# Finishing four tiles of the feed-forward output four blocks ahead of the others, with the embedding gate's scales on GpSimd and the last tile's stores made separate

**Profile.** The page is one execution under the profiler, slowest core; times in us unless marked ns, Lnnn a source line. Parts: engine busy times, 40 slices in busy tenths (PEclk is TensorE's granted clock), DMA queues, the critical chain, the costliest instruction groups (busy, mean ns, idle before and its releaser), DMA issues.

```text
span 2172.4 us, 25390 instructions; the slowest of 8 cores (2158.4 to 2172.4 us)
## 1 busy us (share of the span) xinstructions
PE 2011.7 (93%) x9936; PEld 924.9 (43%) x9936; DVE 594.9 (27%) x926; ACT 472.0 (22%) x981; POOL 99.3 (5%) x139
## 2 busy tenths in 40 slices
PE   2898999999999999999899999999999999996694
PEld 1343444444444444444344444444444444443341
DVE  3553666533221122117201100111000101125335
ACT  2462444300111111116300010000000101124443
POOL 0000111100000000000000000000000000000000
PEclk8998999999999999999999999999999999998897
DMA  8145131644435443748654344344435344546043
GB/s 205 59 121 94 17 62 16 102 73 73 79 67 88 70 76 59 155 78 228 145 93 75 71 83 100 63 76 77 78 59 98 68 80 85 104 115 140 0 88 155
DMA packets 49746, 194.18 MB, mean 89 GB/s; under 512 B 3259, under 2 KB 4667, under 8 KB 43612
## 3 DMA queue, kind: packets, MB, share of 16 engines
q0 software_dynamic: 38640, 137.44, 36.6%
q1 hardware_dynamic: 10988, 55.13, 7.5%
HBM read 313.20 MB, written 16.78 MB: 152 GB/s over the span
## 4 chain that ended last, share of the span: by engine, by line
PE 86%; DMA 5%; DVE 4%; ACT 3%; issue 2%; SPq 0%; DVEq 0%; ACTq 0%; POOL 0%; POOLq 0%
PE bank L367 84%; ACT arena L355 3%; DVE arena L358 2%; DMA arena<-w_v 1%; DMA arena<-xp 1%; DMA arena<-w_ffu 1%; PE bank L375 1%; DVE arena L361 1%; DMA arena<-w_mix 1%; DVE arena L507 1%; DVE arena L421 0%; DMA out<-arena 0%; SPq L388 0%; DVE arena L1161 0%; DVEq L157 0%
## 5 line engine op out<-in xcount | busy, mean ns | idle before, releaser
L367 PE MATMUL bank<-arena 128*128 128x512 bf16 (+4 forms) x9280 | 1972.7, 374 | 55.4 <-DVE arena L358 25.0
L367 PEld LDWEIGHTS bank<-arena 128*128 128x128 bf16 (+2 forms) x9280 | 882.5, 99 | 1119.7 <-issue 113.1
L358 DVE TENSOR_TENSOR arena<-bank,arena 128x512 f32<-128x512 f32 (+4 forms) x432 | 313.8, 739 | 1387.5 <-PE bank L367 1224.2
L355 ACT ACTIVATE arena<-bank 128x512 f32<-128x512 f32 (+7 forms) x400 | 222.3, 563 | 1553.3 <-PE bank L367 1129.5
L355 ACT ACTIVATE arena<-arena 128x1 f32<-128x1 f32 (+4 forms) x392 | 214.7, 562 | 72.7 <-DVE arena L1337 15.1
L375 PE MATMUL bank<-arena 128*128 128x128 bf16 x656 | 53.1, 233 | 75.3 <-DVE arena L421 41.3
L361 DVE SCALAR_TENSOR_TENSOR arena<-arena 128x512 f32<-128x512 f32 (+3 forms) x73 | 84.0, 1151 | 14.7 <-DMA out<-arena 7.0
L375 PEld LDWEIGHTS bank<-arena 128*128 128x128 bf16 x656 | 44.3, 105 | 97.3 <-issue 89.2
L358 DVE TENSOR_TENSOR arena<-arena 128x512 f32<-128x512 f32 (+2 forms) x112 | 62.5, 564 | 9.4 <-ACT arena L355 5.3
L343 POOL DMA_DIRECT2D arena<-w_ffu x44 | 31.4, 713 | 617.0 <-PE bank L367 535.3
L361 DVE SCALAR_TENSOR_TENSOR arena<-bank,arena 128x256 bf16<-128x256 f32 (+1 forms) x56 | 31.9, 570 | 45.8 <-ACT arena L355 25.4
(11 more groups left out here) (26 smaller groups left out, 58.8 us busy)
## 6 DMA issues: line engine op xcount, KB each, us to landing
arena<-w_ffu POOLq DMA_DIRECT2D x44, 1024.0 KB, 8.1
arena<-w_gate POOLq DMA_DIRECT2D x16, 1536.0 KB, 12.5
arena<-w_fd POOLq DMA_DIRECT2D x16, 1408.0 KB, 10.0
arena<-x SPq DMA_DIRECT2D x16, 1024.0 KB, 6.7
arena<-w_conv POOLq DMA_DIRECT2D x8, 1536.0 KB, 12.8
arena<-xp SPq DMA_DIRECT2D x8, 1024.0 KB, 7.1
arena<-w_mix POOLq DMA_DIRECT2D x4, 2048.0 KB, 16.2
x1s<-arena SPq DMA_DIRECT2D x8, 1024.0 KB, 11.2
```

Of the source, the lines that this page charges most:

```text
L355: P.emit("act", lambda e: e.activation(out=out, in_=in_, func=func, **kw), reads=reads, writes=writes, partw=partw)
L358: P.emit("dve", lambda e: e.tensor_tensor(out=out, in0=in0, in1=in1, op=op), reads=reads, writes=writes, partw=partw)
L367: P.emit("pe", lambda e, l=l, r=r, j=j: e.matmul(out_ap, lhsT=l, rhs=r, start=(start and j == 0), stop=(stop and j == n - 1)), reads=reads ...
```

**Timings so far.**

| | before |
|---|---|
| median of 3 runs | 2173.23 us (2172.75 to 2173.97) |
| profiled execution | 2173.91 us |
| its span, slowest core | 2172.4 us |
| PE (TensorE) busy | 2011.7 us, 93% of the span |
| DVE (VectorE) busy | 594.9 us, 27% |
| ACT (ScalarE) busy | 472.0 us, 22% |
| POOL (GpSimd) busy | 99.3 us, 5% |
| PE busy in the 25 us from 1900 / 1975 / 2025 / 2100 us | 25.0 / 14.7 / 14.4 / 25.0 us |
| granted TensorE clock there, share of full speed | 1.00 / 0.84 / 0.73 / 1.00 |
| DMA's mean busy share there | 0.58 / 0.49 / 0.00 / 0.00 |

**Reference program.**

```python
x += rms_norm(mix @ W_o)                      # token mixer: short convolution and gated linear attention
h  = rms_norm(x);  f = (silu(h @ W_gate) * (h @ W_up)) @ W_down        # D = 2048, D_FF = 5632
x += rms_norm(f)
h  = rms_norm(x);  e = sigmoid(h @ W_pg) * (p @ W_pp)                  # p is 256 wide
x += rms_norm(e)
# rms_norm(x) = x * rsqrt(mean(x * x) + 1e-6) * gain
```

**Modification.** Part 3 of `first4` now comes before part 1 of `last4`, and `Post` is started four blocks earlier. Its calls are spread over more blocks: `first4` is finished in the 16 blocks that are left of the down projection, where there were 12. The normed halves (`xn`) and several transposed tiles (`hT3`) lie at other addresses; the drops and loads of residual tiles are put right behind the last block that read the bytes. The gate's scaling by the gain goes from VectorE to GpSimd (but for the very last block). The weights of column blocks 2 and 3 are asked for earlier, one block before the stage that used to precede the request. In the last column block the sum of squares of three column blocks is added up ahead of time, and the norm's scale is made on ScalarE alone from it and from the fourth column block's sum. The last tile's three parts have a buffer record each, so that no part waits for the store of the one before. The conversion of `p` and its transposes are put behind different blocks.

```diff
-    for part, tiles in ((0, first4), (0, last4), (1, first4), (2, first4), (1, last4), (3, first4), (2, last4), (3, last4)):
+    for part, tiles in ((0, first4), (0, last4), (1, first4), (2, first4), (3, first4), (1, last4), (2, last4), (3, last4)):
...
-            todo = paced(post, {0: 0, 1: 3, 2: 5, 3: 8, 4: 10, 5: 12, 6: 14, 7: 16, 8: 18}, {0: 1, 1: 4, 2: 7, 3: 9, 4: 11, 5: 13, 6: 15, 7: 18, 8: 20, 9: 22})
+    ONE = {0: 0, 1: 3, 2: 6, 3: 9, 4: 12, 5: 14, 6: 16, 7: 18, 8: 20}
+    TWO = {0: 1, 1: 4, 2: 8, 3: 10, 4: 13, 5: 15, 6: 17, 7: 19, 8: 21, 9: 23}
...
+            if i == 7 and part == 1:
+                M.drop(hid_r[2])
+                take_X(3, 20480)
+                for t, lo in ((0, 28672), (1, 32768), (4, 36864), (6, 40960)):
+                    take_hT3(t, lo)
+            if i == 7 and part == 2:
+                M.drop(hid_r[3])
+                take_X(4, 45056)
+                take_X(5, 53248)
+                take_hT3(2, 61440)
+            if i == 7 and part == 3:
+                M.drop(hid_r[4])
+                take_X(6, 65536)
+                take_X(7, 73728)
...
     def ple_back(n):
         act(jk, sg, AF.Square, [sb_], [jkb], [ssqpb[i]], accum_out=ssqp[:, i, s:s + 1])
-        if s < 3:
-            tt(m_r[i].ap[:, s * 512:(s + 1) * 512], sg, gbs_r[s].ap, ALU.mult, [sb_, gbs_b[s]], partw=[mb[i]])
+        if s == 3 and i == 7:
+            tt(out, sg, gbs_r[s].ap, ALU.mult, [sb_, gbs_b[s]], wr, part)
+        else:
+            P.emit("pool", lambda e: e.tensor_tensor(out=out, in0=sg, in1=gbs_r[s].ap, op=ALU.mult), reads=[sb_, gbs_b[s]], writes=wr, partw=part)
...
     def sum_of(i):
-        P.emit("dve", lambda e: e.reduce_sum(out=st[:, 0:1], in_=ssqp[:, i, :], axis=mybir.AxisListType.X), reads=[ssqpb[i]], writes=[stb[i]])
+        P.emit("dve", lambda e: e.reduce_sum(out=st[:, 0:1], in_=ssqp[:, i, 0:3], axis=mybir.AxisListType.X), reads=[ssqpb[i]], writes=[stb[i]])
+        P.emit("dve", lambda e: e.tensor_scalar(out=st[:, 0:1], in0=st[:, 0:1], scalar1=1.0 / D, scalar2=EPS, op0=ALU.mult, op1=ALU.add), reads=[stb[i]], writes=[stb[i]])
+
+    def rstd_of(i):
+        st = stats[:, i, :]
+        act(st[:, 1:2], ssqp[:, i, 3:4], AF.Ln, [ssqpb[i], stb[i]], [stb[i]], scale=1.0 / D, bias=st[:, 0:1])
+        act(st[:, 2:3], st[:, 1:2], AF.Exp, [stb[i]], [stb[i]], scale=-0.5)
...
-    sum_of(6)
-    rstd_ops(stats[:, 6, :], stb[6], D)
+    rstd_of(6)
     ple_front(7, 3, False)
     ple_back(31)
-    finish(6, 0, 1536)
-    sum_of(7)
-    rstd_ops(stats[:, 7, :], stb[7], D)
-    finish(6, 1536, 2048)
+    rstd_of(7)
+    finish(6, 0, 2048)
     store(6, 0, 2048)
+    ends = {}
     for c0, c1 in ((0, 768), (768, 1536), (1536, 2048)):
-        finish(7, c0, c1)
-        store(7, c0, c1)
+        ends[c0] = Buf(f"end{c0}", Xb[7].all_events())
+    for c0, c1 in ((0, 768), (768, 1536), (1536, 2048)):
+        finish(7, c0, c1, ends[c0])
+        store(7, c0, c1, ends[c0])
```

More of the change, by code:

```diff
@@ L1157, in embed, with embed_cast @@
         P.dma("sp", f"ldp{j}", lambda e: e.dma_start(out=pst[j].ap, in_=p_d[i * 128:(i + 1) * 128, :]), writes=[pstb[j]])
+    def embed_cast(i):
+        j = i % 2
+        P.emit("dve", lambda e: e.tensor_copy(out=pbf[j].ap, in_=pst[j].ap), reads=[pstb[j]], writes=[pbfb[j]])
     def embed_flip(i):
         j = i % 2
-        P.emit("dve", lambda e: e.tensor_copy(out=pbf[j].ap, in_=pst[j].ap), reads=[pstb[j]], writes=[pbfb[j]])
         bk, bb = every.next()
@@ L1172, in build_program @@
         if 10 <= fc < 26 and fc % 2 == 0:
-            embed_flip((fc - 10) // 2)
+            embed_cast((fc - 10) // 2)
+        if 11 <= fc < 27 and fc % 2 == 1:
+            embed_flip((fc - 11) // 2)
     mix_r.bufs += hT2b + mt_rd
@@ L1229, in build_program, with take_xn @@
     take_X(0, 160768)
-    take_hT3(4, 168960)
     post = None
+    def take_xn(j, lo):
+        xn_r.append(at(lo, 4096, BF16))
+        xn_b.append(xn_r[-1].buf(f"xnf{j}"))
     def after_add(j):
@@ L1236, in after_add @@
             take_hT3(5, 155648)
-    for part, tiles in ((0, first4), (0, last4), (1, first4), (2, first4), (1, last4), (3, first4), (2, last4), (3, last4)):
+    for part, tiles in ((0, first4), (0, last4), (1, first4), (2, first4), (3, first4), (1, last4), (2, last4), (3, last4)):
         if tiles is first4:
             fd_load(3, part)
+        if (part, tiles) == (1, first4):
+            M.drop(*hid_r[0:2])
+            take_X(1, 0)
+            take_X(2, 8192)
+            xn_r, xn_b = [], []
+            take_xn(0, 16384)
+            take_xn(1, 168960)
+        if (part, tiles) == (3, first4):
+            post = Post(lambda j: [(X[j][:, 0:1536], m_r[j].ap, X[j][:, 0:1536], [mb[j]], [Xb[j]]),
+                                   (X[j][:, 1536:2048], tl[j], X[j][:, 1536:2048], [tlb[j]], [Xb[j]])],
+                        lambda j: (X[j], Xb[j]), None, 2, hT3, hT3b, [r.ap for r in xn_r], xn_b, Banks([0, 1, 2, 3]), after_add)
+            todo = paced(post, ONE, TWO)
+            n_blk["n"] = 0
         for i in tiles:
@@ L1244, in build_program @@
                 evict(i, 3, *bks[i])
+            if i == 7 and part == 1:
[12 more added lines that the diff above has]
+                take_X(7, 73728)
+                take_hT3(3, 81920)
+                take_hT3(7, 86016)
             if post is not None:
                 step()
[L1247 to L1261, removed]
-            todo = paced(post, {0: 0, 1: 3, 2: 5, 3: 8, 4: 10, 5: 12, 6: 14, 7: 16, 8: 18}, {0: 1, 1: 4, 2: 7, 3: 9, 4: 11, 5: 13, 6: 15, 7: 18, 8: 20, 9: 22})
[L1263 to L1273, removed]
     ple = {}
@@ L1325, in ple_back, with finish @@
         if s < 3:
-            tt(m_r[i].ap[:, s * 512:(s + 1) * 512], sg, gbs_r[s].ap, ALU.mult, [sb_, gbs_b[s]], partw=[mb[i]])
+            out, wr, part = m_r[i].ap[:, s * 512:(s + 1) * 512], (), [mb[i]]
         else:
[L1328 to L1333, removed]
+            out, wr, part = sg, [sb_], ()
+        if s == 3 and i == 7:
+            tt(out, sg, gbs_r[s].ap, ALU.mult, [sb_, gbs_b[s]], wr, part)
+        else:
+            P.emit("pool", lambda e: e.tensor_tensor(out=out, in0=sg, in1=gbs_r[s].ap, op=ALU.mult), reads=[sb_, gbs_b[s]], writes=wr, partw=part)
     def sum_of(i):
         st = stats[:, i, :]
-        P.emit("dve", lambda e: e.reduce_sum(out=st[:, 0:1], in_=ssqp[:, i, :], axis=mybir.AxisListType.X), reads=[ssqpb[i]], writes=[stb[i]])
-    def finish(i, c0, c1):
+        P.emit("dve", lambda e: e.reduce_sum(out=st[:, 0:1], in_=ssqp[:, i, 0:3], axis=mybir.AxisListType.X), reads=[ssqpb[i]], writes=[stb[i]])
[4 more added lines that the diff above has]
+        act(st[:, 2:3], st[:, 1:2], AF.Exp, [stb[i]], [stb[i]], scale=-0.5)
+    def finish(i, c0, c1, xb=None):
         r = stats[:, i, 2:3]
@@ L1345, in finish, with store @@
                 o = 1536 if m is sg else 0
-                stt(X[i][:, a:b], m[:, a - o:b - o], r, X[i][:, a:b], ALU.mult, ALU.add, rds + [stb[i]], [Xb[i]])
-    def store(i, c0, c1):
-        P.dma("sp", f"stx{i}", lambda e: e.dma_start(out=out_d[i * 128:(i + 1) * 128, c0:c1], in_=X[i][:, c0:c1]), reads=[Xb[i]])
+                stt(X[i][:, a:b], m[:, a - o:b - o], r, X[i][:, a:b], ALU.mult, ALU.add, rds + [stb[i]], [xb or Xb[i]])
+    def store(i, c0, c1, xb=None):
+        P.dma("sp", f"stx{i}", lambda e: e.dma_start(out=out_d[i * 128:(i + 1) * 128, c0:c1], in_=X[i][:, c0:c1]), reads=[xb or Xb[i]])
     for s, tiles in ((0, first4), (1, first4), (0, last4), (1, last4)):
         for i in tiles:
-            ple_block(i, s, False)
+            ple_front(i, s, False)
+            if i == 7 and s == 0:
+                ple_part(2, 0, 10)
+                ple_part(2, 10, 18)
+            if i == 7 and s == 1:
+                ple_part(3, 0, 7)
+                ple_part(3, 7, 18)
+            if len(done) > 1:
+                ple_back(len(done) - 2)
             step()
     assert not todo, todo
+    for i in range(8):
+        ple_front(i, 2, True)
+        ple_back(len(done) - 2)
     M.drop(*xn_r)
-    ple_part(2, 0, 10)
-    ple_part(2, 10, 18)
+    more = [at(16384 + 2048 * j, 2048) for j in range(2)]
+    sgs = sgs + [(r.ap, r.buf(f"sg{j}")) for j, r in enumerate(more)]
+    ple_back(23)
     for i in range(8):
[L1360 to L1364, removed]
+        sum_of(i)
     for i in range(7):
-        if i > 1:
-            sum_of(i - 2)
         ple_front(i, 3, False)
         if i > 1:
-            rstd_ops(stats[:, i - 2, :], stb[i - 2], D)
-        ple_back(len(done) - 2)
+            rstd_of(i - 2)
+        if i > 0:
+            ple_back(len(done) - 2)
         if i > 1:
@@ L1374, in build_program @@
             store(i - 2, 0, 2048)
-    sum_of(5)
-    rstd_ops(stats[:, 5, :], stb[5], D)
+    rstd_of(5)
     ple_back(30)
```

**Effect.** Faster: a run takes 2.5% less time than it did.

| | before | after |
|---|---|---|
| median | 2173.6 us (2172.75 to 2174.62, 4 runs) | 2118.77 us (2116.36 to 2119.47, 4 runs) |
| ratio, 95% interval | | 0.9746 (0.9729 to 0.9762) |
| span of the profiled execution, slowest core | 2172.4 us | 2114.8 us |
| last matmul ends, and from there to the end | 2142.37 us, 30.0 us | 2096.06 us, 18.7 us |

The kernel became 55 us (2.5%) faster.

The account below looks back on a forecast made before the run. The prediction took TensorE to bound the kernel around the change, waiting for VectorE between 1951.7 and 2057.9 us. Its terms summed as 2173 - 32 - 11 = 2130 us, with a range of 2112 to 2152 us.

Parts of the forecast that it names:

- main term: Between down projection and embedding: some 32 of the 48 us lost to waits and lower clock come back.
- mechanism: Before the embedding: tiles finish only just before their embedding block; four blocks more of lead (9.5 us) finish first transposes earlier.
- The later transposes of p lie off the path: Transposes of `p`, moved later: forecast to lie off the path, with no time counted for them in the sum.
- The tail: After the last matmul: earlier last gate, no 4.27 us store between the last tile's parts; 11 of 30 us gained.
- The remaining loss: Before the embedding: the rest of the 48 us stays, as residual tiles 4 to 7 and embedding weights load late.
- The 1408 KB load: Load at the embedding's start: the longest took 23.1 us, more than the four blocks (15.6 us) before it is wanted.
- The rival, gates that wait for GpSimd's scales: First 24 embedding blocks: 2 us more each, 48 us, with new load waits giving 2180 us; chance of slower 0.03.

**Why the prediction was right in its direction and range, and where it was wrong.**

The main cause of the gain of 55 us is the new order and spacing of the calls that finish the feed-forward's tiles: put alone into the kernel before, they took it from about 2174 to 2143.4 us, 31 us less. Putting the conversion and the transposes of `p` back together in the changed kernel cost 10.8 us, and the tail between last matmul and end shrank from 30.0 to 18.7 us. These three sum to 53 us; the scales on GpSimd, put back to VectorE, cost 1.5 us, within the spread of the runs. The earlier requests for weights were not tried alone; with the late ones, in the kernel with new order and spacing alone, TensorE waited for the embedding's weights only once, 3.7 us in the first block.

**The size of the main term was right.** The prediction took the stretch after 1951.7 us, set the work at the undisturbed 0.216 us a matmul against it, found 48 us lost to waits and a lower clock, and expected 32 us of them back. The new order and spacing alone measured 31 us; the trace of the whole change has 34 us. The same reckoning for after, from tile 0's transposes at 1932.1 us to the last matmul's end at 2096.1 us, leaves 163.9 - 653 x 0.2158 - 8.4 = 14.6 us lost, where 16 us had been forecast. But the prediction had worked out no sum for its 32 us, and as the mechanism it gave for them failed, that they came so near is in good part luck.

**Its mechanism failed.** The step was: TensorE waits "because a tile is finished only just before the embedding block that needs it". Of the six long waits of before only one, 4.74 us, was of that kind. The other five, 30.4 us, stood where an embedding block and a tile's transposes, next to each other or one block apart, used the same pair of PSUM banks: the blocks take four pairs in turn, the transposes two of these, and the second user waits until the first one's results are read out. The read-out was late because other work stood ahead of it in ScalarE's stream. Ahead of tile 3's transposes in the kernel before, the block's matmuls ended at 1977.7 us, but ScalarE squared a whole residual tile (128x2048, 1.9 us) and scaled half of it (1.1 us) before it came to the block's gate at 1980.68 us (chain of waits):

```profile
1976.85 2.10 ACT arena L355 x3
...
1980.68 0.59 ACT arena L355
```

VectorE, whose product of gate and projection empties the pair, stood idle until then, and TensorE with it (VectorE, then TensorE):

```profile
1982.87 0.69 DVE L358 TENSOR_TENSOR arena<-bank,arena 128x512 f32<-128x512 f32 x1 [6.41 <-ACT arena L355]
```

```profile
1983.70 1.87 PE L375 MATMUL bank<-arena 128*128 128x128 bf16 x16 [5.99 <-DVE arena L358]
```

With nothing but the transposes' pairs exchanged, so that five such neighbours came back while the lead stayed, the changed kernel took 2139.6 us, 21 us more: 16.0 us in TensorE's waits (26.6 us against 10.6 us from 1900 us on), and the rest beside the lower clock (0.85 against 0.95 from 1955 to 2060 us). So by difference (no run had the lead with shared pairs and nothing else) the lead with shared pairs is worth 31 - 21 = 10 us, and 21 us more once the neighbours lie on different pairs. The two need one another: the same exchange in the kernel before took waits of 14.8 us from the pairs, but tiles then came late for 5.3 us more, and it gained only 9 us (2164.1 us). The prediction had read who released TensorE, VectorE, and not which buffer it released.

**"The later transposes of p lie off the path" was wrong,** and is the term that the sum lacked. The conversion stood in VectorE's stream behind the product that ends a feed-forward block, and the transposes stood in TensorE's stream right behind that block, so TensorE stood still for the end of the product and the conversion:

```profile
1189.25 0.69 DVE L358 TENSOR_TENSOR arena<-bank,arena 128x512 bf16<-128x512 f32 x1 [6.22 <-PE bank L367]
...
1189.85 0.28 DVE L1161 CAST arena<-arena 128x256 bf16<-128x256 f32 x1
...
1190.40 0.27 PE L375 MATMUL bank<-arena 128*128 128x128 bf16 x2 [1.26 <-DVE arena L1161]
```

Eight times 1.26 us are the 10.1 us in that kernel's waits. With conversion and transposes together again, the changed kernel took 2129.6 us, 10.8 us more. The conversion itself takes only 0.28 us; what counts here is the place of its consumer in the stream of the engine that bounds the kernel. With this term the sum is 2173 - 32 - 11 - 10 = 2120 us, against 2118.77 us measured.

**The tail was right, 11 us forecast and 11.3 us measured.** The prediction named two parts: a last gate that no longer stands behind scales waiting for VectorE, and no store between the last tile's parts. The last gate starts 0.9 us after the last matmul, where it was 10.5 us:

```profile
2096.93 0.60 ACT L355 ACTIVATE arena<-bank 128x512 f32<-128x512 f32 x1
```

ScalarE no longer waits there for the sums and additions of tiles 5 and 6 on VectorE. With one record again for the last tile's three parts, so that each addition waits for the store ahead of it, the kernel took 2123.7 us, 4.9 us more. The other 6.4 us of the tail are left for the gate and the norm's scale by difference; they were not tried alone. The gate itself starts 9.6 us sooner against the last matmul, but VectorE, busy from then on but for one break of 0.9 us, then sets the pace.

**The remaining loss was put down to loads; little of it is theirs.** The 1408 KB load that the prediction expected TensorE to wait for cost no wait in the trace. A smaller one of the same burst did, for 2.7 us. The rest is the one pair that still cost a long wait (4.97 us, a tile's transposes and a block one block apart), tiles not yet scaled (2.0 us), and the lower clock beside these: 0.86 of full speed from 1975 to 2000 us, 1.00 again from 2000 us, after the waits.

**The rival, gates that wait for GpSimd's scales, did not come.** A scale took 1.27 us where VectorE read PSUM beside it, well under a block of 18 matmuls (3.9 us), and neither TensorE nor ScalarE, which makes the gates, shows a wait for GpSimd from 1940 us on. With the scales on VectorE instead the kernel took 2120.3 us.

**What to carry to other kernels.**

A wait on an engine is not yet a cause: ask which buffer it released, and write the banks in use beside the order of the blocks. When a rotation of PSUM banks serves two kinds of work, set the second one's pairs against the first's, and give it lead as well; here other pairs alone brought 9 us, lead alone 10 us by difference, both 31 us. An operation of a bounding engine that waits for a short operation elsewhere should stand a block behind it in its own stream, not next to it.

**What the runs showed of the hardware that had not been expected.**

GpSimd and VectorE slow each other where both work from SBUF. GpSimd's multiplication of 128x512 float32 by 128x512 took 1.27 us on average from 2010 to 2075 us, while VectorE's products read PSUM, and 2.36 us from 2078 us on, beside VectorE's additions of two SBUF operands:

```profile
L1344 POOL TENSOR_TENSOR arena<-arena 128x512 f32<-128x512 f32 x16 | 20.3, 1268 | 31.7 <-DVE arena L358 28.9 <-DVE arena L1349 2.6
```

```profile
L1344 POOL TENSOR_TENSOR arena<-arena 128x512 f32<-128x512 f32 x6 | 14.2, 2363 | 8.5 <-ACT arena L355 7.2 <-DVE arena L358 1.3
...
L361 DVE SCALAR_TENSOR_TENSOR arena<-arena 128x512 f32<-128x512 f32 x8 | 10.1, 1264 | 0.7
```

That addition, shown with 1.26 us, took 0.75 us in the kernel with all scales on VectorE. So in the tail GpSimd's scales give back what they take off VectorE, whose own scale there takes 0.69 us. The Trainium skill, "SBUF — State Buffer", section "Who interferes with whom", says that "only the shared port pair causes contention, and it's an exclusive lock"; by that rule the later one waits for the whole of the other's instruction. The trace agrees: a scale that started at 2087.45 us, while an addition of 1.8 us from 2087.13 us ran, took 2.62 us, about the addition's rest of 1.5 us and its own 1.27 us.
